# Column sums of squares in two sets of products instead of three, with one more VectorE add and seven warm-up products between the sets

### Which function is being tuned?

```python
def _rmsnorm(x, gain):
    x32 = x.astype(jnp.float32)
    y = x32 * lax.rsqrt(jnp.mean(x32 * x32, axis=-1, keepdims=True) + EPS)
    return y.astype(x.dtype) * gain

c_act = jax.nn.silu(c)
mod = c_act @ w_mod[layer] + b_mod[layer]
shift, scale, gate = jnp.split(mod, 3, axis=-1)
h = _rmsnorm(x, norm_gain[layer]) * (1.0 + scale[:, None, :]) + shift[:, None, :]
proj = h @ w_in[layer]
...
x = x + gate[:, None, :] * y
return _rmsnorm(x, final_gain)
```

### Which lines change?

VectorE makes a sixth add, of the sums of chunks 4, 5 and of 6, 7. TensorE runs two sets of products instead of three, the second behind that add. Between the sets it issues four warm-up products, waits for the seventh square, and issues three more.

```diff
-            for n, (into, other) in enumerate(((0, 1), (2, 3), (0, 2), (4, 5), (6, 7))):
-                dve.wait_ge(s_sq, (2, 4, 4, 6, 8)[n])
-                if n == 2:
-                    dve.wait_ge(s_acc, 2)
+            for n, (into, other) in enumerate(((0, 1), (2, 3), (0, 2), (4, 5), (6, 7), (4, 6))):
+                dve.wait_ge(s_sq, (2, 4, 4, 6, 8, 8)[n])
+                if n in (2, 5):
+                    dve.wait_ge(s_acc, n)
                 v.tensor_tensor(sq[:, into, :], sq[:, into, :], sq[:, other, :], ALU.add).then_inc(s_acc, 1)
...
-            for n, k in enumerate((0, 4, 6)):
-                pe.wait_ge(s_acc, n + 3)
+            for n, k in enumerate((0, 4)):
+                pe.wait_ge(s_acc, 3 * n + 3)
                 for j in range(QT):
                     ins = t_.matmul(bank[0][:, j:j + 1], sq[:, k, j * P:(j + 1) * P], ones[:, 0:1],
-                                    start=(k == 0 and j == 0), stop=(k == 6), skip_group_check=True)
+                                    start=(k == 0 and j == 0), stop=(k == 4), skip_group_check=True)
+                if k == 0:
+                    keep_warm(4)
+                    pe.wait_ge(s_sq, 7)
+                    keep_warm(3)
             ins.then_inc(s_ss, 1)
             keep_warm(5)
```

### Where does the old version spend its time?

How to read it: one execution, slowest core, us unless ns; L and a number is a source line. 1 busy time by engine, 2 the same in 40 slices (tenths; PEclk the granted TensorE clock), 3 DMA queues, 4 the chain that set the end, 5 groups by cost and what they waited for, 6 DMA issues and landing times.

```text
span 173.1 us, 2427 instructions; the slowest of 8 cores (169.5 to 173.1 us)
## 1 busy us (share of the span) xinstructions
PE 163.1 (94%) x912; PEld 123.6 (71%) x912; DVE 111.2 (64%) x213; ACT 74.2 (43%) x119; POOL 27.2 (16%) x35
## 2 busy tenths in 40 slices
PE   7989999999999999976999999999999999999970
PEld 5878978888888875834576877667888865679640
DVE  2467799999998701009998998599997051263042
ACT  2772654455553275119668065225030362444020
POOL 6600100000100420000056031017700000000001
PEclk9996999999999999996999999999999999999998
DMA  4999999999999619986182868479953359996001
GB/s 155 232 318 289 337 317 354 315 348 334 318 358 340 209 44 257 248 238 218 49 312 89 322 204 196 136 233 273 278 222 121 119 138 284 317 266 202 14 0 61
DMA packets 10252, 39.24 MB, mean 227 GB/s; under 512 B 1153, under 2 KB 1153, under 8 KB 9346
## 3 DMA queue, kind: packets, MB, share of 16 engines
q1 hardware_dynamic: 10242, 39.10, 72.0%
HBM read 38.83 MB, written 0.26 MB: 226 GB/s over the span
## 4 chain that ended last, share of the span: by engine, by line
PE 40%; issue 27%; DMA 17%; DVE 6%; ACT 4%; POOL 3%; SPq 2%; POOLq 0%; ACTq 0%
PE bank L960 19%; PE bank L1017 12%; DMA raw<-w_units 11%; DMA mod_in<-mod_t 6%; PE bank L993 3%; PE bank L968 3%; POOL w_lo L403 3%; DVE mod_in L637 2%; ACT w_hi L423 2%; DVE w_lo L653 1%; SPq L330 1%; PE bank L931 1%; ACT h_hi L453 1%; DVE raw L648 1%; PE bank L1049 1%
## 5 line engine op out<-in xcount | busy, mean ns | idle before, releaser
L1017 PE MATMUL bank<-w_lo,h_hi 128*128 128x512 f32 x64 | 26.7, 418 | 2.5 <-DVE w_lo L653 2.5
L423 ACT ACTIVATE w_hi<-raw 128x1024 fp32r<-128x1024 f32 x16 | 16.9, 1058 | 20.8 <-DMA raw<-w_units 20.6
L1017 PE MATMUL bank<-w_hi,h_lo 128*128 128x512 f32 x64 | 25.5, 399 | 0.0
L1017 PE MATMUL bank<-w_hi,h_hi 128*128 128x512 f32 x64 | 25.5, 398 | 0.0
L403 POOL TENSOR_TENSOR w_lo<-raw,w_hi 128x1024 fp32r<-128x1024 f32 x7 | 17.1, 2454 | 50.5 <-ACT w_hi L423 50.5
L637 DVE CUSTOM_DVE_ANT_0 mod_in<-mod_in,c_act,x_all 128x1024 f32<-128x1024 f32 x16 | 19.9, 1276 | 0.3 <-DMA mod_in<-mod_t 0.3
L993 PE MATMUL bank<-raw,h_own 128*64 128x256 f32 x160 | 19.8, 390 | 0.0
L653 DVE TENSOR_TENSOR w_lo<-raw,w_hi 128x1024 fp32r<-128x1024 f32 x10 | 12.2, 1221 | 11.0 <-ACT w_hi L423 10.1
L1017 PEld LDWEIGHTS bank<-w_lo,h_hi 128*128 128x128 f32 x64 | 12.2, 191 | 8.3 <-issue 3.1
L993 PEld LDWEIGHTS bank<-raw,h_own 128*64 128x64 f32 x160 | 10.8, 139 | 7.9 <-issue 3.3
L748 DVE CUSTOM_DVE_ANT_0 probs<-bank,tri 128x512 f32<-128x512 f32 x8 | 5.4, 691 | 15.2 <-PE bank L1074 7.9
(11 more groups left out here) (140 smaller groups left out, 247.1 us busy)
## 6 DMA issues: line engine op xcount, KB each, us to landing
raw<-w_units SPq DMA_DIRECT2D x40, 512.0 KB, 8.0
mod_in<-mod_t SPq DMA_DIRECT2D x7, 1024.0 KB, 15.3
raw<-gate_t SPq DMA_DIRECT2D x8, 512.0 KB, 5.1
raw_late<-w_units SPq DMA_DIRECT2D x4, 512.0 KB, 9.5
x_all<-x_in SPq DMA_DIRECT2D x2, 512.0 KB, 6.8
mod_in<-mod_t SPq DMA_DIRECT2D x2, 512.0 KB, 10.4
x_all<-x_in SPq DMA_DIRECT2D x1, 544.0 KB, 3.6
x_all<-x_in SPq DMA_DIRECT2D x2, 256.0 KB, 8.3
```

The lines of the kernel that those rows point to most:

```text
L423: a.activation(hi_of(w), raw_of("w", w), ACT.Copy).then_inc(s_whi, 1)
L1017: ins = t_.matmul(bank[j][:, :], h[:, kk, j * P:(j + 1) * P], src[:, k * SEQ:(k + 1) * SEQ], start=(kk == 0 and n == 0), stop=(kk == KC - ...
```

### How fast was the old version?

| what | value |
| --- | --- |
| median of 3 runs | 175.36 us (174.36 to 177.33) |
| the profiled execution's own time | 174.9 us |
| its span, slowest core (5) | 173.1 us |
| spans of the 8 cores | 169.5 to 173.1 us |
| TensorE products busy | 163.1 us (94%) |
| VectorE busy | 111.2 us (64%) |
| ScalarE busy | 74.2 us (43%) |
| granted TensorE clock, mean of core 5 | 0.976 |

### What was predicted before the run?

It took the chain through VectorE's queue, not TensorE, to bound the first 20 us. Clock -1.1 us and add +0.4 us gave -0.7 us, so 174.7 us, range 173.5 to 176.2.

### What happened to the run time?

Change in run time: -1.3%.

The kernel after took 172.95 us (median of 6; 172.81 to 177.21), the kernel before 175.73 us in the same comparison. The ratio is 0.987, 95% interval 0.9827 to 0.9914: faster by 1.3%, clear of noise and within 2%. The prediction was 174.7 us with 173.5 as its lower end, so the direction was right and the gain three times too small: 0.013 x 175.73 = 2.3 us against 0.7.

The account below looks back on a forecast made before the run.

Parts of the forecast that it names:

- Removing the third set of products is worth nothing by itself: Prologue, TensorE: the three sets of column products end at 13.86, before VectorE's 1.28 us sum, so removing one gains nothing.
- The sixth add of VectorE costs 0.4 us: Prologue, VectorE: the add takes 0.69 us, 0.32 us idle hides part; first modulation sum and mean start about 0.4 us later.
- The second set still ends under the sum: Prologue, TensorE: the second set runs from about 13.5 to 14.55 and ends under VectorE's modulation sum, at about 14.8.
- The clock term of 1.1 us: Spreading of the inverse root: 2.05 us at half clock, about 0.95 at full; a later or absent fall gives back 1.1 us.
- A shift in the prologue reaches the end: From 25 us TensorE works without a break, 32.93 us in one piece; most of a shift ahead should reach the end.
- The strongest way to the other side: Clock falls anyway, TensorE idling 0.7 us before the second set: add's +0.4 us plus some tenths in first projection, 176.1 us.

### Why the direction was right and the size wrong

**The main cause.** The change is faster because seven 128-column warm-up products between the two sets of one-column products keep TensorE's granted clock at 1.00 (2.4 GHz) through the norm. In the profiled execution before, the grant fell to 0.50 (1.2 GHz) in all eight cores, somewhere between 13 and 21 us; in the one after, in none. With the seven products taken out of the changed kernel alone it took 175.22 us, ratio 1.0031 to the kernel before, against 172.95 us with them. With the seven made one column wide it took 176.45 us, ratio 1.0149. Mean clock over cores: 0.981 before, 0.992 after, 0.979 without the products. A core that lost the clock ahead of its last microseconds has a mean clock of 0.987 or less, one that did not 0.988 or more, in 63 of the 64 cores profiled; by that sign 180 of 192 cores lost it before and 1 of 40 after.

**Removing the third set of products is worth nothing by itself: right for core 5.** In six cores before it ended under a 1.28 us sum of VectorE, or within 0.1 us of its end. In cores 0 and 1, where the clock fell during the sets, the mean waited 0.45 and 0.76 us for it. But it isn't neutral beside the warm-up products. With the seven products added to the three sets of before the kernel took 174.12 us, ratio 0.9975 (0.992 to 1.0029), though the mean clock was 0.990. In its profiled execution the last sets ended after the sum in seven cores of eight and held the mean, by 0.61 us in one and by 0.26 to 6.26 us in the others. That the merged set is what lets the filler fit is the likely reading, from one execution.

**The sixth add of VectorE costs 0.4 us: right in core 5, too little elsewhere.** From the last square to the first modulation sum it is 1.44 us after and was 1.04 us in core 5 before, where a late transfer hid part of the add. In five other cores it was 0.64 or 0.65 us, so the add costs 0.8 us there, and 0.63 us on average over the eight (0.82 to 1.45).

**The second set still ends under the sum: not in every core.** It holds in six cores. Where the last squares come close behind the first set, the warm-up products are still running when the add is done. Core 5 after, timeline: the set starts at 13.61, and the mean waits for it.

```profile
11.97 1.81 PE L905 MATMUL bank<-ones 128*128 128x128 f32 x14
...
12.74 1.28 DVE L637 CUSTOM_DVE_ANT_0 mod_in<-mod_in,c_act,x_all 128x1024 f32<-128x1024 f32 x1
...
13.61 0.95 PE L923 MATMUL bank<-ones,sq 128*128 128x1 f32 x8
...
14.60 0.16 DVE L672 TENSOR_SCALAR var<-bank 128x4 f32<-128x4 f32 x1 [0.57 <-PE bank L923]
```

That costs 0.57 us, here and in core 7. They ended at 169.2 and 170.5 us and so did not set the time.

**The clock term of 1.1 us: the mechanism right, the size read from a mild case.** It priced the fall by one operation, the spreading of the inverse root, in core 5: 2.05 us before and 0.95 forecast. After it took 1.13, so in that core the term was 0.9 us. In cores 0 and 1 before, the fall was twice as long and began under the column sums, so three things in a row were late. Core 0 before, timeline:

```profile
13.01 1.86 PE L923 MATMUL bank<-ones,sq 128*128 128x1 f32 x8 [0.39 <-DVE sq L669]
14.74 2.48 PE L905 MATMUL bank<-ones 128*128 128x128 f32 x10
17.01 1.92 PE L931 MATMUL bank<-ident,rstd 128*128 128x128 f32 x8
```

The set took 1.86 us (1.05 after), so the mean waited for it; the ten warm-up records behind it took 2.48 us (1.36 after), so the broadcast began at 17.01 although the inverse root was there from about 16.1; and the broadcast took 1.92. From the start of the first modulation sum to the second chunk's scaled copy it was 12.5 and 12.8 us in cores 0 and 1 before, 11.3 us in core 5, and 10.4 or 10.5 us in the five cores after that nothing else held (11.05 us in cores 5 and 7, where the mean waited for the second set, and 11.5 us in core 3, where weights landed late). So the clock was worth 0.9 us in core 5 but 2.1 to 2.4 us in cores 0 and 1. The changed kernel without its warm-up products shows the same price between cores of one execution. From the end of the last square to that copy the one core that kept the clock took 11.85 us, three cores with a fall of 3.4 us took 12.77 us, and four with one of 6.8 us took 13.7 to 14.2 us: 0.9 us and 1.8 to 2.4 us.

**The step that failed: one core's sum was taken for the time of the kernel.** The sum was -1.1 us for the clock and +0.4 us for the add, -0.7 us, both read in core 5. From the end of the last square to the second chunk's scaled copy, which holds both terms, core 5 before took 12.4 us, cores 0 and 1 before 13.4 us, and the five unheld cores after 11.9 us: a gain of 0.5 us in core 5 and of 1.5 us in the two cores that lost the clock longest. The mean span fell by 0.60 us (170.69 to 170.09), near the forecast, but partly by luck: over the eight cores the part of this stretch behind the start of the modulation sum, where the clock counts, shrank by 1.06 us on average, and the part ahead of it, where the add counts, grew by 0.63, which leaves 0.43. The metric is the slowest of eight, and which core that is depends above all on who loses the clock longest: the slowest span fell by 1.55 us (172.69 to 171.14) and the time by 2.3 us by the ratio, whose interval is 1.5 to 3.0 us. Against the 24 later executions of the kernel before the time fell by 1.56 us (174.48 to 172.92), so that what the first comparison shows beyond 1.55 us may be no more than the few executions of the kernel before that it had. In 19 of the 24 executions of before the slowest core had a mean clock of 0.976 or less, which only 22% of all cores had. In the profiled execution core 5 itself was slowest, and it lost the clock twice. Windows of core 5 before, 77 to 83 us:

```profile
77.00:78.00 1.00, 0.00 (x0) 0.00 (x0) 0.00 (x0) 0.90 (x1) 0.00 (x0) 1.00 0.80 205
78.00:79.00 1.00, 0.00 (x0) 0.00 (x0) 0.81 (x1) 1.00 (x3) 0.00 (x0) 1.00 0.87 246
79.00:80.00 1.00, 0.54 (x1) 0.46 (x2) 0.97 (x2) 0.96 (x3) 0.00 (x0) 0.77 1.01 287
80.00:81.00 1.00, 1.00 (x4) 0.80 (x3) 0.88 (x3) 1.00 (x1) 0.00 (x0) 0.50 0.69 279
...
82.00:83.00 1.00, 1.00 (x5) 0.53 (x6) 1.00 (x3) 1.00 (x1) 0.00 (x0) 0.52 0.08 33
```

TensorE waited 2.5 us for a weight unit that landed late, and then ran about 3.4 us at half clock. From the start of the last products of its first projection to the end, core 5 took 115.3 us; the seven other cores took 112.3 us on average. The forecast took its terms from this core and passed over the second 6 in the clock row of the page. The same pair, a long wait near 80 us and a fall, is in the two slowest cores of the changed kernel without its warm-up products (174.1 and 174.2 us; waits of 1.9 and 2.5 us) and in no core of the profiled execution after, whose longest wait there was 1.5 us. But it is also in a core of the kernel before with four warm-up products added (172.6 us; a wait of 2.15 us). Whether the change makes that wait rarer, or whether it was luck of the transfers, no experiment tried; it stays open.

**A shift in the prologue reaches the end: right.** One more unused add of 0.69 us on the path of the changed kernel gave 173.76 us against 172.95, 0.8 us more, with the mean clock unchanged at 0.992. The mean span grew by 0.50 us and the slowest by 0.95.

**The strongest way to the other side, the clock falling all the same because TensorE still waits ahead of the second set: it hardly happened.** In core 0 after, TensorE was idle for 0.77 us there, and the grant held. By their mean clock, 39 of 40 cores kept it. In the profiled execution with one more unused add behind the inverse root it fell in one core of eight, which was the slowest (173.1 us).

### What carries over to other kernels?

Where a kernel is timed by its slowest core, price a change in every core's trace and compare the maxima: one that removes a rare or uneven loss is worth more than in the average core (0.60 us against 1.55 us here). Look along the whole clock row for every low slice, and add to the stretch's own products what their lateness holds up behind them. Filler belongs in a wait only if what follows in the same queue still ends in time: with the third set left in, seven filler products kept the mean clock at 0.990 and the ratio was 0.9975. And price an added instruction where nothing hides it: the add that cost 0.4 us in the core with a late transfer cost 0.8 us in five others.

### What did the runs show of the hardware that was not expected?

A TensorE that the records show busy 1.00 can lose its clock. With fourteen records of one-column products in 1.70 us in place of fourteen 128-column ones in 1.81 us, the grant fell to 0.50 in all eight cores; with the wide ones it fell in none of the profiled execution's eight. The Trainium skill, in "TensorE: Matmul & The Clock Gate", Part 1, says that activity releases the throttle and that the ratio is set by how busy the engine has been recently. The traces agree that the grant depends on what ran before, and it takes two levels in them, 0.50 and 1.00; they add that the busy share of the profile isn't the same thing as that activity. What exactly is counted the runs don't show.

A wait of TensorE did not always cost the clock. 0.77 us of it, between wide products and a one-column set, left the grant at 1.00. Near 80 us, waits of 1.5 and 1.7 us in two cores of the kernel before left it at 1.00. Waits of 1.9 to 2.5 us in four cores of three kernels were followed by a fall to 0.50, and one of 2.1 us, in the kernel before with seven warm-up products added, was not.
